# A decoder block on eight cores: another order of square sums, index products and softmax scaling, with new engine orders

## The edit

- The x pieces become five (the last two of one chunk each), each one contiguous in HBM, and the small columns before them grow from 40 to 64.
- ScalarE squares all eight chunks; VectorE adds all of them with seven additions, and TensorE sums once (4 matmuls into one bank) instead of twice. The variance is one instruction, and the two `mod_sum` of chunk 0 stand behind it. `keep_warm` counts change. The normalised chunk 0, `h_hi` of chunk 0 and the copy of the broadcast are no longer cut in halves.
- The first weight unit is loaded and split in two halves, and chunk 0 takes `w_lo` before `h_lo`.
- The index queries are kept packed (`q_t`), and two index products each use 64 of the 128 rows of the array, one the upper and one the lower ones, into two banks.
- `invert` now also scales the 128x512 probabilities on VectorE, ahead of `transposes`. `values` takes the value tile as the stationary side and gives head dims by queries, so `y_scale` and `y_transpose` go.
- The lists of ScalarE, VectorE and TensorE for the middle and the end are written in another order.
- In the final norm the variance is made before the second product with the gain.

```diff
-N_SMALL = 4 * KC + 8
+N_SMALL = 64
+X_PIECES = [range(0, 2), range(2, 4), range(4, 6), range(6, 7), range(7, 8)]
@@ sync
-            for i in range(KC // 2):
-                c = slice(0 if i == 0 else N_SMALL + 2 * i * SEQ, N_SMALL + 2 * (i + 1) * SEQ)
-                sp.dma_start(x_all[:, c], x_in[:, c]).then_inc(s_x[i], 16)
+            for i, chunks in enumerate(X_PIECES):
+                c = slice(0 if i == 0 else N_SMALL + chunks.start * SEQ, N_SMALL + chunks.stop * SEQ)
+                sp.dma_start(x_all[:, c], x_in[P * c.start:P * c.stop].rearrange("(p w) -> p w", p=P)).then_inc(s_x[i], 16)
+                if e == 0:
+                    sp.dma_start(raw[:, 0, 0:HALF], src[:, 0:HALF]).then_inc(s_w0, 16)
+                    sp.dma_start(raw[:, 0, HALF:D_MODEL], src[:, HALF:D_MODEL]).then_inc(s_raw[0], 16)
@@ vector, head
+            for n, (into, other) in enumerate(((0, 1), (2, 3), (0, 2), (4, 5), (0, 4), (0, 6), (0, 7))):
...
+                v.tensor_tensor(sq[:, into, :], sq[:, into, :], sq[:, other, :], ALU.add).then_inc(s_acc, 1)
+            dve.wait_ge(s_ss, 1)
+            v.tensor_scalar(var[:, :], bank[0][:, 0:QT], 1.0 / D_MODEL, EPS, ALU.mult, ALU.add).then_inc(s_var, 1)
             mod_sum(0, 1)
-            add_squares(6, 7, 7)
...
             mod_sum(0, 0)
@@ vector, invert
                 v.reciprocal(p_rec[:, p:p + 1], p_sum[:, p:p + 1]).then_inc(s_rec, 1)
+                dve.wait_ge(s_rec, p + 1)
+                v.tensor_scalar(probs[:, p % 2, :], probs[:, p % 2, :], p_rec[:, p:p + 1], None, ALU.mult).then_inc(s_pn, 1)
@@ tensor, head
-            keep_warm(20)
...
+            keep_warm(10)
+            pe.wait_ge(s_sq, 6)
+            keep_warm(4)
+            pe.wait_ge(s_sq, 7)
+            keep_warm(3)
+            pe.wait_ge(s_acc, 7)
@@ tensor, index
-                t_.matmul(bank[idx_bank[j]][:, :], bd[:, 0, j, :], ki[:, :], start=True, stop=True).then_inc(s_is, 1)
+                for j in (2 * n, 2 * n + 1):
+                    r = slice(j % 2 * HEAD, (j % 2 + 1) * HEAD)
+                    t_.matmul(bank[idx_bank[j]][:, :], q_t[r, 2 * n:2 * n + 2, :], ki[r, :],
+                              start=True, stop=True).then_inc(s_is, 1)
@@ tensor, transposes and values
-                pe.wait_ge(s_exp, p + 1)
+                pe.wait_ge(s_pn, p + 1)
...
-                    ins = t_.matmul(bank[PV_BANK][:, 0:P], pt[:, p % 2, j * P:(j + 1) * P], vv[:, j, p, :],
+                    ins = t_.matmul(bank[b][:, p % 4 * P:(p % 4 + 1) * P], vv[:, j, p, :], pt[:, p % 2, j * P:(j + 1) * P],
                                     start=(j == 0), stop=(j == QT - 1))
@@ tensor, the list of the middle, its beginning
             own_unit(0, 0)
+            value_tile(0, 0, 1)
+            value_tile(0, 0, 2)
             own_unit(0, 1)
```

More of the change, by code:

```diff
@@ L175, in build @@
         s_c = sem("c_loaded")
-        s_x = [sem(f"x_loaded{i}") for i in range(KC // 2)]
+        s_x = [sem(f"x_loaded{i}") for i in range(len(X_PIECES))]
         s_scale = sem("first_scale_loaded")
+        s_w0 = sem("first_half_of_first_unit_loaded")
+        s_w0h = sem("first_half_of_first_unit_hi")
         s_mod = [sem(f"mod_loaded{i}") for i in range(MODS)]
@@ L444, in _ @@
             tanh(0)
-            square(0)
             tanh(1)
-            square(1)
-            square(2)
-            square(3)
-            square(4)
-            square(5)
-            square(7)
-            split_hi(0)
+            for k in range(KC):
+                square(k)
+            split_hi_first()
             for k in range(KC):
@@ L705, in _ @@
             v = nc.vector
-            def add_squares(into, other, squares):
-                dve.wait_ge(s_sq, squares)
-                v.tensor_tensor(sq[:, into, :], sq[:, into, :], sq[:, other, :], ALU.add).then_inc(s_acc, 1)
             def silu(half):
@@ L920, in _ @@
             split_lo(W_NO["qi", 3])
+            split_lo(W_NO["v0", 1])
+            forget()
             weight_columns()
-            split_lo(W_NO["v0", 1])
             gate_sum(3)
-            mask_front()
             accumulate(0)
@@ L1079, in _ @@
                         split(pe, k)
-                    w, h = ((hi_of(k), h_hi), (hi_of(k), h_lo), (lo_of(k), h_hi))[n]
+                    w, h = ((hi_of(k), h_hi), (hi_of(k), h_lo), (lo_of(k), h_hi))[n if n == 0 or k else 3 - n]
                     for t in tiles:
+                        if k == 0 and n == 0 and t == 4:
+                            pe.wait_ge(s_whi, 1)
+                            pe.wait_ge(s_cact, 2)
                         if k == 0 and n == 0 and t == 6:
-                            pe.wait_ge(s_rs, 2)
-                            pe.wait_ge(s_xv, 2)
+                            pe.wait_ge(s_rs, 1)
                         ins = t_.matmul(bank[t][:, :], w[:, t * P:(t + 1) * P], h[:, k, 0:SEQ],
@@ L1190, in logits @@
                     pe.wait_ge(s_min, p)
-                pe.wait_ge(s_bd, 4 if p < 4 else 6)
+                pe.wait_ge(s_bd, 2 if p < 4 else 4)
                 if p == 7:
@@ L1302, in _ @@
             value_tile(0, 3, 2)
-            logits(1)
             value_tile(0, 3, 3)
@@ L1306, in _ @@
             logits(2)
+            own_unit(2, 3)
+            value_tile(1, 0, 2)
+            value_tile(1, 1, 2)
             transposes(0)
[L1308 to L1312 removed]
             value_tile(1, 0, 0)
             value_tile(1, 1, 0)
[L1315 to L1318 removed]
+            value_tile(1, 0, 1)
             value_tile(1, 1, 1)
[L1320 removed]
             value_tile(1, 0, 3)
             value_tile(1, 1, 3)
[L1323 to L1334 removed]
+            value_tile(1, 2, 2)
+            own_transpose(2)
+            value_tile(1, 2, 1)
+            value_tile(1, 2, 0)
+            value_tile(1, 3, 0)
+            value_tile(1, 3, 1)
+            logits(3)
+            value_tile(1, 2, 3)
+            key_part(0)
+            value_tile(1, 3, 2)
+            key_part(1)
+            value_tile(1, 3, 3)
+            transposes(1)
+            key_part(2)
+            key_part(3)
+            own_unit(3, 0)
+            values(0)
+            transposes(2)
+            logits(4)
+            values(1)
+            own_unit(3, 1)
+            own_unit(3, 2)
+            own_unit(3, 3)
             transposes(3)
[L1336 to L1337 removed]
             values(2)
[L1339 to L1341 removed]
+            logits(5)
             values(3)
[L1343 removed]
             own_transpose(3)
[L1345 removed]
             transposes(4)
             logits(6)
[L1348 removed]
+            own_unit(4, 0)
             own_unit(4, 1)
             own_unit(4, 2)
+            own_unit(4, 3)
+            logits(7)
             transposes(5)
[L1352 removed]
             values(4)
[L1354 to L1356 removed]
             values(5)
@@ L1359, in _ @@
             own_transpose(4)
+            transposes(6)
+            out_pair(0)
+            out_pair(1)
             values(6)
             transposes(7)
[L1362 to L1363 removed]
+            out_pair(2)
+            out_pair(3)
             values(7)
[L1365 to L1367 removed]
             for p, i in [(p, i) for i in range(3) for p in range(4, PAIRS)]:
@@ L1421 @@
         shifted[:, :, SEQ - rows.stop:] = x_cols[:, :, 0:rows.stop]
+        x_in = [np.concatenate([small, shifted[:, 0:2].reshape(P, 2 * SEQ)], 1)]
+        x_in += [shifted[:, r.start:r.stop] for r in X_PIECES[1:]]
+        x_in = np.concatenate([piece.reshape(-1) for piece in x_in])
         in_maps.append({
-            **shared, "x_in": np.concatenate([small, shifted.reshape(P, KC * SEQ)], 1),
+            **shared, "x_in": x_in,
             "x_own": np.ascontiguousarray(x[rows].reshape(OWN, 2, HALF).transpose(1, 0, 2).reshape(P, HALF)),
```

377 lines of the change are left out of this document (148 added, 229 removed).

## The program it belongs to

```python
c_act = silu(c)
shift, scale, gate = split(c_act @ w_mod + b_mod, 3)
h = rmsnorm(x, norm_gain) * (1 + scale) + shift
q_a, k_a, v_a, f, g_a, q_b, k_b, v_b, q_i, k_i, w_i, g_b = split(h @ w_in)
y_a = softmax(q_a k_a / 8 + cum_f[t] - cum_f[s], causal) v_a * silu(g_a)    # 8 heads of 64
score = sum_h w_i[h] * relu(q_i[h] . k_i)                                   # 8 index heads
y_b = softmax over the 128 keys with the best score (ALiBi) v_b * silu(g_b) # 8 heads
x = x + gate * (concat(y_a, y_b) @ w_out)
return rmsnorm(x, final_gain)
```

## Baseline

| | us |
|---|---|
| median of 3 runs | 195.09 (194.24 to 196.05) |
| the profiled execution, its own time | 195.16 |
| its span, slowest core (core 7) | 193.0 |
| spans of the other cores | 185.9 to 192.0 |

### Profiler output for the unedited kernel

One profiled execution on the slowest core, in us unless ns is written; L12 is line 12 of the kernel. 1 busy time (PEld: TensorE's weight loads), 2 busy tenths in 40 slices (PEclk: granted clock), 3 DMA queues, 4 the chain that ended last, 5 costly groups with the idle time before them and its releaser, 6 DMA issues.

```text
span 193.0 us, 2333 instructions; the slowest of 8 cores (185.9 to 193.0 us)
## 1 busy us (share of the span) xinstructions
PE 175.2 (91%) x812; PEld 137.5 (71%) x812; DVE 136.2 (71%) x229; ACT 103.2 (53%) x160; POOL 61.6 (32%) x45
## 2 busy tenths in 40 slices
PE   7968999999999599999993999999999998999961
PEld 5658877888886378876670877887887884779850
DVE  0375588888899892496369969799995334679562
ACT  2632245555315579584644539562414928999530
POOL 7900400000000004064404466079232424375611
PEclk9996699999999969999999999999999999999996
DMA  5999999999974341994099624808090379981001
GB/s 156 204 326 323 319 334 326 341 351 330 322 267 152 115 168 42 262 325 132 20 258 290 214 92 116 322 17 311 0 305 25 109 211 286 363 287 54 0 0 54
DMA packets 9964, 39.22 MB, mean 203 GB/s; under 512 B 1121, under 2 KB 1121, under 8 KB 9058
## 3 DMA queue, kind: packets, MB, share of 16 engines
q1 hardware_dynamic: 9954, 39.09, 63.4%
HBM read 38.82 MB, written 0.26 MB: 203 GB/s over the span
## 4 chain that ended last, share of the span: by engine, by line
PE 50%; DVE 6%; DMA 6%; issue 5%; ACT 4%; POOL 0%; POOLq 0%; ACTq 0%
PE bank L1148 20%; PE bank L1115 6%; DMA raw<-w_units 6%; PE bank L1093 4%; PE bank L1238 4%; PE bank L1213 3%; PE bank L1195 3%; PE bank L1085 3%; PE bank L1165 2%; PE bank L1202 2%; DVE mod_in L726 1%; DVE raw L737 1%; PE bank L1194 1%; PE bank L1131 1%; DVE h_lo L750 1%
## 5 line engine op out<-in xcount | busy, mean ns | idle before, releaser
L411 POOL TENSOR_TENSOR w_lo<-raw,w_hi 128x1024 fp32r<-128x1024 f32 (+1 forms) x18 | 45.2, 2517 | 105.2 <-ACT w_hi L434 105.2
L434 ACT ACTIVATE w_hi<-raw 128x1024 fp32r<-128x1024 f32 x41 | 42.3, 1052 | 17.4 <-DMA raw<-w_units 17.3
L743 DVE TENSOR_TENSOR w_lo<-raw,w_hi 128x1024 fp32r<-128x1024 f32 (+1 forms) x24 | 29.6, 1240 | 5.8 <-ACT w_hi L434 5.7
L1148 PE MATMUL bank<-w_lo,h_hi 128*128 128x512 f32 x64 | 28.4, 444 | 0.9 <-POOL w_lo L411 0.9
L1148 PE MATMUL bank<-w_hi,h_lo 128*128 128x512 f32 x64 | 25.4, 396 | 0.0
L1148 PE MATMUL bank<-w_hi,h_hi 128*128 128x512 f32 x64 | 25.3, 396 | 0.0
L471 ACT ACTIVATE h_hi<-x_all,mod_c 128x512 fp32r<-128x512 f32 (+1 forms) x9 | 6.9, 768 | 27.3 <-DVE mod_c L731 23.5
L726 DVE CUSTOM_DVE_ANT_0 mod_in<-mod_in,c_act,x_all 128x1024 f32<-128x1024 f32 x16 | 20.0, 1281 | 0.0
L1115 PE MATMUL bank<-w_lo,h_hi 128*128 128x512 f32 x40 | 16.8, 419 | 0.0
L1115 PE MATMUL bank<-w_hi,h_hi 128*128 128x512 f32 x40 | 15.8, 396 | 0.0
L1148 PEld LDWEIGHTS bank<-w_lo,h_hi 128*128 128x128 f32 x64 | 12.0, 188 | 5.2 <-POOL w_lo L411 1.3
(11 more groups left out here) (155 smaller groups left out, 307.1 us busy)
## 6 DMA issues: line engine op xcount, KB each, us to landing
raw<-w_units SPq DMA_DIRECT2D x41, 512.0 KB, 7.1
mod_in<-mod_t SPq DMA_DIRECT2D x7, 1024.0 KB, 15.2
raw<-gate_t SPq DMA_DIRECT2D x8, 512.0 KB, 9.3
raw_late<-w_units SPq DMA_DIRECT2D x4, 512.0 KB, 9.1
x_all<-x_in SPq DMA_DIRECT2D x3, 512.0 KB, 8.4
mod_in<-mod_t SPq DMA_DIRECT2D x2, 512.0 KB, 12.2
x_all<-x_in SPq DMA_DIRECT2D x1, 532.0 KB, 4.4
xo<-x_own SPq DMA_DIRECT2D x1, 256.0 KB, 3.3
```

The lines of the kernel that those rows point to most:

```text
L411: g.tensor_tensor(lo_of(w)[:, c], raw_of("w", w)[:, c], hi_of(w)[:, c].bitcast(F32), ALU.subtract)\
L434: a.activation(hi_of(w), raw_of("w", w), ACT.Copy).then_inc(s_whi, 1)
L743: v.tensor_tensor(lo_of(w)[:, c], raw_of("w", w)[:, c], hi_of(w)[:, c].bitcast(F32), ALU.subtract)\
L1148: ins = t_.matmul(bank[j][:, :], h[:, kk, j * P:(j + 1) * P], src[:, k * SEQ:(k + 1) * SEQ], start=(kk == 0 and n == 0), stop=(kk == KC - ...
```

## Forecast, written ahead of the run

TensorE, busy 91% of the span, bounds the slowest core. Core 1: 192.0 - 1.8 (head) - 0.9 (turning) - 1.7 (index) - 2.0 (stalls) - 0.15 (end) + 1.0 (scaling) = 186.4, plus 2.2 gives 188.6 us; range 185.2 to 192.5.

## On the chip

The edit saved 3.3% of the run time.

The changed kernel takes **189.11 us** (median of four: 187.62, 188.81, 189.40 and once 202.44; the first three alone have 188.81), the kernel before in the same comparison 195.0. The ratio is 0.967, interval 0.959 to 0.975. The forecast was 188.6, range 185.2 to 192.5. The profiled execution took 187.62 us, 2.0 more than the span of its slowest core.

The account below looks back on a forecast made before the run.

Parts of the forecast that it names:

- The head: Before TensorE's first product: squares summed 2.3 us earlier, less 0.5 for the second weight half, gains 1.8 us.
- rival A: The head gives more: the clock holds, 187.0 us; with x also landing sooner, 185.4; chance 0.2.
- TensorE's own work: Fewer or overlapping TensorE products: 0.9 us from turning the values and 1.7 from the index products.
- The index pair: Two index products on separate row halves run at once, taking about 0.9 us and not 1.7; saves 1.7 us in all.
- turning of values: The turning of the value tiles on TensorE goes, eight tiles in all: 0.9 us less.
- The middle: Core 7's TensorE stalls of 3.23 us for `qrow` and 0.87 for `w_lo` go, 4.1 us there; 2.0 credited to the kernel.
- the credit of 2.0 us for core 1: Stalls saved on core 1, last once core 7 gains: taken as about half of core 7's 4.1 us.
- Rival B: The orders give little: index pairs run one behind the other (+1.7), stalls only move (+2.0), 192.3 us; chance 0.2.
- The scaling: VectorE's eight scalings between exp and `transposes`, 0.49 us each, mostly hidden, cost 1.0 us near the end.
- Rival C: Slower: VectorE's scalings wait for GpSimd splits and bound the softmax chain; 197.0 us with four on the path; chance 0.04.
- The end: In the final norm, the variance ahead of the second gain product saves 0.15 us, half of a 0.4 us product's wait.
- The sum: All terms taken from core 1's 192.0 us give 186.4, plus 2.2 beyond the span: 188.6 us.

Follow-up runs that it names:

- the repeat: The changed kernel itself measured once more, nothing altered: 188.84 us, ratio 0.976 to the kernel before.
- `a_strided`: The changed kernel with x laid out as before (strided, 40 small columns), in the same five pieces: 194.9 us.
- `a_gwarm`: The changed kernel with the second gate sum moved behind the last `h_lo` and 9 idle products in place of 3 and 5 in the head: 191.14 us.
- `a_onehalf`: The changed kernel with both index products of a pair on the same 64 rows: 190.5 us, ratio 0.983 to the kernel before.
- `a_noscale2`: The changed kernel without the eight scalings of the probabilities, output unnormalised, second run: 191.52 us, ratio of the medians 0.977.
- the doubling: The changed kernel with each scaling followed by a second one by 1.0 on VectorE: 196.48 us.
- `a_gates2`: The changed kernel with VectorE's second gate sum moved behind the last `h_lo` of the first stage, second run: 191.14 us, ratio 0.976.
- `a_gates`: The changed kernel with VectorE's second gate sum moved behind the last `h_lo` of the first stage, first run: 187.75 us, ratio 0.969.
- `b_head2`: The kernel before with the new head alone, old lists for the middle and end, second run: 194.01 us.

## Afterwards

### Why the prediction was nearly right

The value was right to 0.5 us: 188.6 forecast, 189.11 measured. Part of that is luck: a term of 1.7 to 2.0 us that the sum put at nothing, the shorter products, made up for an index gain half as large as forecast, an end that got longer and small losses beside them.

**The head** (forecast 1.8 us). The last chunk starts 2.0 us earlier on the mean (1.5 in the repeat), 2.4 on core 7, so the size holds, but two of its links were off, in opposite directions. The last addition was to end near 14.5 us and ended at 13.6, as x landed at 10.8 on core 7 and not at 13.1. That is what rival A named, though `a_strided` gives the contiguous pieces only 0.4 to 0.9 us of it on the mean; the rest is the fifth piece or chance. The chain from there to the first product was taken as long as before, 7.4 us; it is 21.39 - 13.63 = 7.8, as GpSimd takes 2.85 us for its two powers and the broadcast waits for the second. The 0.5 us taken off for the second half of `w_hi` held: on core 7 the first product gained 2.8 us and the first `h_lo` 2.4. The forecast that the clock falls again held on core 7 and four others, not on cores 2, 5 and 6. `a_gwarm` shows that the idle gaps of 0.9 to 1.3 us ahead of the sum and the broadcast go together with the fall: filled, no core fell.

On core 0 the first product came only 0.1 us sooner than in the kernel before (22.9 against 23.0), and it is now the slowest core. On core 1, slowest but one before, the head gave 4 us. The forecast took one figure for all.

**TensorE's own work.** The index pair was taken at 0.86 us for both; it takes 1.06, so the two save 1.3 and not 1.7. Behind each pair the next twelve products take 0.23 us longer, which the products behind an index product of the kernel before did not (18 in 4.23 us against 4.21 elsewhere). Net the pairs save 0.9, half of the forecast. Its main point, that the halves run at once, is shown by `a_onehalf`. The Trainium skill, TensorEngine Tiling (Array Packing), Theoretical Speedup, gives up to 2x for such a packing; here it is 1.91/1.06 = 1.8. The turning of values is gone; its 0.9 us was not measured by itself. For both together core 6 gives a check, as it has no stall of size in either kernel: from the start of its last chunk to its end it took 186.8 - 66.14 = 120.7 us before and 182.1 - 65.30 = 116.8 after. Of the 3.9 us, 1.6 are the last chunk itself, which ran at the full clock this time; 2.3 are left, near the 2.6 forecast for pairs and turning, but not for the reasons given. Pairs 0.9, turning 0.9 and shorter products 1.7 to 2.0, less 0.5 at the end, would be 3.0 to 3.3. So 0.7 to 1.0 us is lost again in small pieces, among them a wait of 0.24 us for the scaling and transposes that take 0.60 and 0.66 us where they took 0.44.

**The middle.** Both stalls of core 7 are gone, as forecast, and what was named as next late, the block copy on ScalarE, is what TensorE waits for in the repeat. The step that failed is the credit of 2.0 us for core 1, "about half" of core 7's 4.1. It was not read from core 1's rows. They were there to read: core 1 had lost 0.44 us to a `w_lo` and 1.72 us to the softmax copy `y_s`, and nothing to `qrow`. TensorE's row on core 1 in the kernel before:

```profile
161.00 0.68 PE L1213 MATMUL bank<-vv,pt 128*128 128x128 f32 x4 [1.72 <-ACT y_s L568]
```

The sum of the two, 2.2 us, is near the credit by luck, and on core 0 0.24 + 0.57 = 0.8 us have come in their place (above, 162 to 164 us). Rival B said that stalls only move as loads come as late as before. It holds in part: 0.4 to 1.0 of 1.5 us are left.

**The scaling** (forecast +1.0). The single instruction was sized right: 488 ns is the median of core 0's eight, the mean 657. Those that meet a GpSimd split take 1.1 to 2.7 us, as the earlier trace rows led to expect, and TensorE waited 0.24 us for the one that stands in core 6's chain. Rival C needed three held scalings with nothing queued between; there is no such place. What the scalings cost the span lies between nothing (`a_noscale2`) and 1.2 us (from the doubling); this stays open.

**The end** (forecast 0.15 less). It takes 0.5 us more. The step that failed is that half of the gain product was waited for: the variance waits for TensorE's sum in either order.

**The sum**, once more, on the slowest cores: core 1's 192.0 before against core 0's 185.6 after, 6.4 us. The last chunk starts 68.5 - 66.1 = 2.4 us earlier; 2.3 are, as on core 6, TensorE's own work and the shorter products, with the scalings and the end in it; stalls of 2.2 us went and 0.8 came, 1.4; 0.3 are not accounted for. The forecast for the same difference was 5.6, and the adder was 2.0 and not 2.2. That would make 187.6, the profiled execution's own time. The median lies 1.5 higher, and 1.2 without the run of 202.44: the slowest core and its span change from run to run. The repeat's profile had core 4 last, at 187.2.

### What to carry to other kernels

When one program runs on eight cores and the slowest counts, read the stalls of each slow core and not only of the slowest: after a change another one is last, with other stalls. A shortened head need not pay in full: here the old order behind it gave part back in a new stall. A change that looks like bookkeeping, here 24 more columns ahead of x and the blocks, went together with a faster pace of every product; compare a plain stretch of products in both kernels before any gain is put down to the steps that were meant to bring it. And where one engine waits for a chain on another, ask which unneeded instruction stands in it: the cheapest gain found was one row sum moved behind the operation that TensorE waits for, 1.1 us in the one comparison with the changed kernel beside it.

### What the runs showed of the hardware

- Two fp32 products of 64 rows by 512 columns into two banks take 1.06 us together when they use different row halves, 1.91 us on the same half, 0.86 us each on all 128 rows before.
- Behind such a pair the next twelve products take 2.95 us in the chain where twelve elsewhere take 2.72. The Trainium skill, TensorEngine Tiling (Array Packing), Key Properties, says that a change of the tiling mode drains the array; these 0.2 us fit that, but the same 0.2 us stand behind other small products as well (six products behind the own transposes take 1.59 us, elsewhere 1.36), and no run here took them apart.
- x in contiguous pieces landed 0.4 to 0.9 us sooner on the mean than in strided ones of the same sizes. The rate of core 7's DMAs from 5 to 9 us does not show it: 238 GB/s in one profile of the contiguous pieces and 206 in the other, 204 with the strided ones, 192 before.
- The same 128x512 product takes 0.234 us with 40 small columns ahead of x in SBUF and x strided in HBM, 0.227 to 0.228 with 64 columns and x in blocks, at a granted clock of 1.00 in both, on lists old and new; which of the two does it was not taken apart.
- With idle products of 128 columns in two gaps of about a microsecond TensorE stayed at 2.4 GHz through the head on eight cores of eight; without them, in `a_gates2`, it fell to 1.2 GHz on six, and on three to six in the other profiles of this head.
- With the stall ahead of the last chunk at 1.2 us instead of 2.4 the chunk ran at the full granted clock on all eight cores, in each of three profiles (`a_gates`, `a_gates2`, `a_gwarm`: 5.7 to 5.8 us). Behind 2.3 to 2.4 us it took 7.2 to 7.4 on eight cores in the kernel before, on five and six in the changed kernel and its repeat, and on two in `b_head2`.
- VectorE's scaling of 128x512 takes 0.49 us by itself and 1.1 to 2.7 us beside a GpSimd split; an operation of 8x512 took 2.63 us there.
